# A fused three-layer block on eight cores: the first chunk of tokens and the first two chunks of value weights in two parts each

**Trace summary.** How to read it: one execution, slowest core, us unless ns; L and a number is a source line. 1 busy time by engine, 2 the same in 40 slices (tenths; PEclk the granted TensorE clock), 3 DMA queues, 4 the chain that set the end, 5 groups by cost and what they waited for, 6 DMA issues and landing times.

```text
span 475.9 us, 7168 instructions; the slowest of 8 cores (472.6 to 475.9 us)
## 1 busy us (share of the span) xinstructions
PE 453.5 (95%) x2806; PEld 393.4 (83%) x2806; DVE 211.8 (44%) x395; ACT 219.8 (46%) x394; POOL 182.6 (38%) x114
## 2 busy tenths in 40 slices
PE   0999999999999999889999999999999999998997
PEld 0788878877788778668898899999999998787785
DVE  1994354445554466457633434333333221634322
ACT  2970563633425645678321555444444742335600
POOL 0003023303324105576810529998888720011300
DMA  7970444132023022210833655555555699960001
GB/s 144 294 240 0 131 158 155 49 129 90 0 69 110 0 90 95 79 55 9 259 114 85 201 177 176 179 178 179 180 186 193 181 301 339 340 251 12 1 0 46
DMA packets 21882, 65.13 MB, mean 137 GB/s; under 512 B 3164, under 2 KB 6876, under 8 KB 21848
## 3 DMA queue, kind: packets, MB, share of 16 engines
q1 hardware_dynamic: 21848, 64.67, 42.7%
HBM read 62.04 MB, written 0.52 MB: 131 GB/s over the span
## 4 chain that ended last, share of the span: by engine, by line
PE 89%; DVE 4%; ACT 3%; DMA 2%; issue 1%; SPq 0%; DVEq 0%; ACTq 0%
PE ps L1674 14%; PE ps L1675 14%; PE ps L1676 14%; PE ps L2044 10%; PE ps L2139 8%; PE ps L1903 6%; PE ps L1881 3%; PE ps L1702 3%; PE ps L1732 3%; PE ps L1718 2%; DMA weights_in_a<-in_w 2%; PE ps L2124 1%; PE ps L2208 1%; PE ps L1686 1%; PE ps L1753 1%
## 5 line engine op out<-in xcount | busy, mean ns | idle before, releaser
L478 POOL TENSOR_TENSOR weights_a<-weights_in_a,weights_a 128x1024 fp32r<-128x1024 f32 x44 | 105.0, 2397 | 123.4 <-ACT weights_a L626 123.1
L1675 PE MATMUL ps<-xl,weights_a 128*128 128x258 f32 (+3 forms) x376 | 111.7, 297 | 0.0
L1675 PEld LDWEIGHTS ps<-xl,weights_a 128*128 128x128 f32 x376 | 71.2, 189 | 1.5
L1674 PE MATMUL ps<-xh,weights_a 128*128 128x258 f32 (+3 forms) x200 | 64.2, 321 | 0.9 <-DVE h_split L1168 0.9
L1676 PE MATMUL ps<-xh,weights_a 128*128 128x258 f32 (+3 forms) x200 | 61.9, 309 | 0.0
L626 ACT ACTIVATE weights_a<-weights_in_a 128x1024 fp32r<-128x1024 f32 x44 | 46.1, 1055 | 30.1 <-DMA weights_in_a<-in_w 30.1
L1674 PE MATMUL ps<-xl,weights_a 128*128 128x258 f32 (+1 forms) x176 | 50.0, 284 | 0.0
L1676 PE MATMUL ps<-xl,weights_a 128*128 128x258 f32 (+1 forms) x176 | 49.5, 281 | 0.0
L1113 DVE TENSOR_TENSOR split_a<-ps,split_a 128x512 fp32r<-128x512 f32 (+1 forms) x32 | 21.0, 656 | 59.0 <-ACT split_a L645 59.0
L2044 PE MATMUL ps<-weights_a,xh 128*128 128x512 f32 x128 | 34.9, 404 | 12.3 <-ACT weights_a L752 12.3
L1674 PEld LDWEIGHTS ps<-xh,weights_a 128*128 128x128 f32 x200 | 37.7, 188 | 8.1 <-issue 6.7
(11 more groups left out here) (272 smaller groups left out, 939.9 us busy)
## 6 DMA issues: line engine op xcount, KB each, us to landing
weights_in_a<-in_w SPq DMA_DIRECT2D x70, 512.0 KB, 4.4
weights_in_b<-in_w SPq DMA_DIRECT2D x20, 512.0 KB, 4.5
xin<-in_x SPq DMA_DIRECT2D x8, 512.0 KB, 9.2
weights_in_c<-in_w SPq DMA_DIRECT2D x8, 512.0 KB, 10.1
weights_in_a<-in_w SPq DMA_DIRECT2D x16, 128.0 KB, 8.0
vback<-vtok SPq DMA_DIRECT2D x4, 448.0 KB, 3.5
xs<-in_x SPq DMA_DIRECT2D x1, 1032.0 KB, 9.6
weights_in_e<-in_w SPq DMA_DIRECT2D x2, 512.0 KB, 14.4
```

The lines of the kernel that those rows point to most:

```text
L478: pool.tensor_tensor(wlo[s][:, :, :], wraw[s][:, :, :], whf[s][:, :, :], ALU.subtract).then_inc(sig(f"w_lo{s}"), 1)
L1674: pe.matmul(dst, whi[s][:, k, :], a, start=(n == 0), stop=False)
L1675: pe.matmul(dst, whi[s][:, k, :], z, start=False, stop=False)
```

**Starting point.**

| what | before |
|---|---|
| time, median of 3 (lowest to highest) | 478.19 us (477.79 to 478.51) |
| time of the profiled execution | 477.67 us |
| its span, slowest core | 475.9 us |
| spans of the 8 cores | 472.6 to 475.9 us |
| TensorE matmuls busy | 453.5 us, 95% |
| VectorE / ScalarE / GpSimd busy | 44% / 46% / 38% |
| TensorE's share of the chain that ended last | 89% |
| first matmul starts at | 12.29 us |

**Reference program.**

```python
def rmsnorm(x, g):
    xf = x.astype(jnp.float32)
    y = xf * lax.rsqrt(jnp.mean(xf * xf, axis=-1, keepdims=True) + EPS)
    return (y * g.astype(jnp.float32)).astype(x.dtype)

# first_block: x is 1 x 1024 x 1024, float32; sb_v is 512 of the output columns
h = rmsnorm(x, norm_g[l])
proj = jnp.einsum('bsd,de->bse', h, w_in[l])
(pool_v, pool_gate, sb_q, sb_k, sb_v, sb_gate,
 mem_q, mem_gate) = jnp.split(proj, split_points, axis=-1)
...
y_sb = stick_breaking_attention(heads(sb_q), heads(sb_k), heads(sb_v)).reshape(B, S, SB_WIDTH)
```

**Change tried.** Tokens of chunk 0 are brought as two transfers of 512 tokens, each rounded and given its low half by itself. The value weights of chunks 0 and 1 are brought chunk by chunk (eight transfers of 128x128 in place of four of 128x256) and rounded chunk by chunk. The order in the queue is tokens 0 first half, weights 0, tokens 0 second half, weights 1, tokens 1. ScalarE and VectorE follow this order. TensorE waits at j = 4 of chunk 0 for the second half of the tokens. The other chunks stay as they are, with their counts moved by one.

```diff
@@ -388,8 +388,14 @@
                     sy.dma_start(raw[s][:, m, :, :].rearrange("p k m -> p (k m)"), wall[b + m])\
                         .then_inc(sig(f"pair_in{s}"), 16)
 
-            def tokens(k):
-                sy.dma_start(xin[:, k, :], xT[:, k, :]).then_inc(sig(f"x_in{k}"), 16)
+            def tokens(k, part=slice(0, S)):
+                done = "x_rest" if part.start else f"x_in{k}"
+                sy.dma_start(xin[:, k, part], xT[:, k, part]).then_inc(sig(done), 16)
+
+            def first_weights(k):
+
+                for p in range(PAIRS):
+                    sy.dma_start(values[2][:, p, k, :], wall[B_V[p]][:, P * k:P * k + P]).then_inc(sig(f"v_first{k}"), 16)
 
             def value_weights(q):
 
@@ -410,8 +416,11 @@
                     sy.dma_start(dst[0:1, 1:2], vtok[P - 1:P, 0:1, :]).then_inc(sig(f"v_back{n}"), 16)
 
             sy.dma_start(vec[:, :], vecs).then_inc(sig("vec_in"), 16)
-            tokens(0)
-            value_weights(0)
+
+            tokens(0, slice(0, HALF))
+            first_weights(0)
+            tokens(0, slice(HALF, S))
+            first_weights(1)
             tokens(1)
             value_weights(1)
             tokens(2)
@@ -751,6 +760,16 @@
                 sc.wait_ge(sig(f"v_in{q}"), 16 * PAIRS)
                 sc.activation(values[0][:, :, ks, :], values[2][:, :, ks, :], ACT.Copy).then_inc(sig("wv_hi"), 1)
 
+            def first_weights_hi(k):
+
+                sc.wait_ge(sig(f"v_first{k}"), 16 * PAIRS)
+                sc.activation(values[0][:, :, k, :], values[2][:, :, k, :], ACT.Copy).then_inc(sig("wv_hi"), 1)
+
+            def first_tokens_hi(a):
+                part = slice(HALF * a, HALF * a + HALF)
+                sc.wait_ge(sig("x_rest" if a else "x_in0"), 16)
+                sc.activation(xh[:, 0, part], xin[:, 0, part], ACT.Copy, scale=vec[:, V_G1:V_G1 + 1]).then_inc(sig("xh_hi"), 1)
+
             def tokens_hi(k):
                 sc.wait_ge(sig(f"x_in{k}"), 16)
                 sc.activation(xh[:, k, :], xin[:, k, :], ACT.Copy, scale=vec[:, V_G1 + k:V_G1 + k + 1])\
@@ -780,10 +799,13 @@
 
             sc.preload_act_table_set("natural_log_exp_and_others")
             sc.wait_ge(sig("vec_in"), 16)
+            first_tokens_hi(0)
+            first_weights_hi(0)
+            first_tokens_hi(1)
+            first_weights_hi(1)
             for k in range(KC):
-                tokens_hi(k)
-                if k == 0:
-                    value_weights_hi(0)
+                if k:
+                    tokens_hi(k)
                 tokens_square(k)
                 if k % 2 and k < KC - 1:
                     value_weights_hi(k // 2 + 1)
@@ -1269,14 +1291,19 @@
 
             def value_weights_lo(q):
                 ks = slice(2 * q, 2 * q + 2)
-                ve.wait_ge(sig("wv_hi"), q + 1)
+                ve.wait_ge(sig("wv_hi"), q + 2)
                 ve.tensor_tensor(values[1][:, :, ks, :], values[2][:, :, ks, :], values[3][:, :, ks, :], ALU.subtract)\
                     .then_inc(sig("wv_lo"), 1)
 
-            def tokens_lo(k):
-                ve.wait_ge(sig("xh_hi"), k + 1)
-                ve.scalar_tensor_tensor(xl[:, k, :], xin[:, k, :], vec[:, V_G1 + k:V_G1 + k + 1], xh.bitcast(F32)[:, k, :],
-                                        ALU.mult, ALU.subtract).then_inc(sig("xh_lo"), 1)
+            def first_weights_lo(k):
+                ve.wait_ge(sig("wv_hi"), k + 1)
+                ve.tensor_tensor(values[1][:, :, k, :], values[2][:, :, k, :], values[3][:, :, k, :], ALU.subtract)\
+                    .then_inc(sig("wv_lo"), 1)
+
+            def tokens_lo(k, part=slice(0, S), turn=0):
+                ve.wait_ge(sig("xh_hi"), turn or k + 2)
+                ve.scalar_tensor_tensor(xl[:, k, part], xin[:, k, part], vec[:, V_G1 + k:V_G1 + k + 1],
+                                        xh.bitcast(F32)[:, k, part], ALU.mult, ALU.subtract).then_inc(sig("xh_lo"), 1)
 
             def tokens_sum(k):
 
@@ -1300,12 +1327,13 @@
                                        vst.bitcast(F32)[:, :, j, 0:64], ALU.subtract), f"v{j}")
 
             ve.wait_ge(sig("vec_in"), 16)
-            for k in range(KC):
+            tokens_lo(0, slice(0, HALF), 1)
+            first_weights_lo(0)
+            tokens_lo(0, slice(HALF, S), 2)
+            first_weights_lo(1)
+            for k in range(1, KC):
                 tokens_lo(k)
-                if k == 0:
-                    value_weights_lo(0)
-                else:
-                    tokens_sum(k)
+                tokens_sum(k)
                 if k % 2 and k < KC - 1:
                     value_weights_lo(k // 2 + 1)
             ve.wait_ge(sig("sq_used"), KC - 1)
@@ -2045,12 +2073,15 @@
 
             for k in range(KC):
                 for part in range(3):
+                    weights_turn = k + 1 if k < 2 else k // 2 + 2
                     if part == 0:
-                        pe.wait_ge(sig("wv_hi"), k // 2 + 1)
-                        pe.wait_ge(sig("xh_hi"), k + 1)
+                        pe.wait_ge(sig("wv_hi"), weights_turn)
+                        pe.wait_ge(sig("xh_hi"), k + 2 if k else 1)
                     else:
-                        pe.wait_ge(*((sig("xh_lo"), k + 1) if part == 1 else (sig("wv_lo"), k // 2 + 1)))
+                        pe.wait_ge(*((sig("xh_lo"), k + 2 if k else 1) if part == 1 else (sig("wv_lo"), weights_turn)))
                     for j in range(6):
+                        if k == 0 and j == 4 and part < 2:
+                            pe.wait_ge(sig(("xh_hi", "xh_lo")[part]), 2)
                         ins = value_steps(j, f"v{j}", part, k, k + part == 0, (k, part) == (KC - 1, 2))
                         if (k, part) == (KC - 1, 2):
                             filled(ins, f"v{j}")
```

**Forecast.** The prediction took TensorE's idle time before its first matmul as the bound: a start 3.6 us earlier, less 0.3 us for chunk 1, gives 3.3 us, so 478.2 - 3.3 = 474.9 us, range 473.8 to 476.8.

**After the run.** The kernel needs nearly the same time, 0.30% less.

| | before | after |
|---|---|---|
| time, median (of 21 executions each) | 478.52 us | 476.81 us |
| ratio after / before, 95% interval | | 0.9970, 0.9959 to 0.9981 |
| span of the profiled execution, slowest core | 475.9 us (core 2) | 476.4 us (core 1) |
| spans of the 8 cores | 472.6 to 475.9 us | 472.5 to 476.4 us |
| first matmul, profiled core / mean of the 8 | 12.29 / 10.16 us | 7.66 / 7.57 us |

The change gains 0.30% (0.19 to 0.41%), 1.4 us of 478.5. In some executions one or more cores ran at a lower mean granted clock (0.982 or less in place of 0.989 to 1) and the kernel, whichever it was, took about 4 us or more longer; the ratios leave out some of these, and the spans compared under "The experiments" leave out all of them.

The account below looks back on a forecast made before the run.

Parts of the forecast that it names:

- What bounds the stage: First 20 us: TensorE stands idle until 12.29 us, waiting for the first value weights; then 144 matmuls run without a wait.
- an earlier end of the stage comes through to the end of the kernel: After the value projection: TensorE releases all later work, so an earlier start should reach the end almost whole.
- The first matmul 3.6 us earlier, at 8.7 us: Kernel start: half the tokens and one chunk's weights land at 7.5 to 8.5 us, rounding takes about 0.6 us.
- The base of that gain: First matmul before the change: 12.29 us, with weights landing at about 11.1 us and 1.06 us of rounding.
- The rest can keep up, 0.3 us taken off for chunk 1: Chunks 1 and 2: their data still come in time; chunk 1 is tight behind four more issues, costing 0.3 us.
- the margins from the old timeline: Low halves: chunk 1 done at 15.5 us, needed at about 16.3 us; chunk 2 at 19.1 us, needed at 20.5 us.
- The slow beginning stays as it was: First twelve matmuls: they take 5.3 us, against 2.88 us for twelve later ones, unchanged and only moved earlier.
- The sum: Whole kernel: a gain of 3.3 us, from 478.2 to 474.9 us.
- The way to the other side: First transfers: cost by pieces, weights land at about 11 us anyway, chunk 1 some 2 us later; about 479.5 us; slower 0.04.

**Why the prediction was only half right.**

The main cause of the small gain: the transfers behind the split ones came later than before, above all the tokens of chunk 1, which landed 1.8 to 3.0 us later (12.45 and 13.69 us against 10.69 us in the mean of eight cores), so that TensorE started earlier and then waited. In the mean of eight cores it started 2.6 us earlier (7.57 against 10.16 us), and reached the end of the value projection 0.3 us earlier (44.78 against 45.05 us); a second trace of the changed kernel gave 2.2 and 0.9 us. Over nine executions beside 23 of the kernel before, the mean span of the cores was 1.3 us shorter. With the transfers of tokens 1 to 3 left out in both kernels, 3.0 us of 3.6 us were left at the same place, and 2.9 us in the mean span. With the changed transfers kept, but TensorE's start put back to 10.2 us, the stage ended at 44.98 us and the mean span was that of the kernel before: 2.3 to 2.65 us of later start cost 1.2 us.

- **What bounds the stage.** The prediction took TensorE's idle time ahead of the first matmul as the bound. Right for the kernel before: no core waited afterwards. In the changed kernel it is supply: the chain of waits goes through the transfer of the tokens of chunk 2 up to 20 us. That an earlier end of the stage comes through to the end of the kernel was right: in nine of ten traces 428.8 to 429.7 us followed it in the mean of the cores.
- **The first matmul 3.6 us earlier, at 8.7 us.** The mechanism was right and the transfers were faster than feared: 7.66 us on the slowest core after, 4.6 us earlier than the slowest core before.
- **The base of that gain.** The 12.29 us came from one core, whose weights landed latest; the other seven started at 9.2 to 10.5 us. So 3.6 us was the gain of the latest core: from 12.29 to 8.58 us, and to 8.89 us in the second trace. The mean gain at the start was 2.6 and 2.2 us. How much of the miss lies here is not shown; the slowest core sets the time, and some core was as late in another trace of the kernel before with fewer transfers (12.42 us).
- **The rest can keep up, 0.3 us taken off for chunk 1.** This is the step that failed: the mechanism was named, the term was mis-sized. TensorE's waits came to 3.2 us on the profiled core, and to 1.96 and 0.87 us in the mean of the cores in the two traces. The prediction read the margins from the old timeline, 0.8 us for chunk 1 and 1.4 us for chunk 2, and held the landing times nearly fixed, though it named four further issues. They are five ahead of the tokens of chunk 1, as these come behind two transfers of tokens and not one. SyncE needs 0.46 us for an issue, and tokens 1 were issued at 5.90 in place of 3.55 us. Their rounding began 1.4 to 2.6 us later in the mean, that of tokens 2 by 2.2 to 3.2 us. On the profiled core TensorE waited 2.20 and 0.99 us.
- **The slow beginning stays as it was.** It nearly did: the first twelve matmuls took 4.6 us on that core (5.3 us before), and six matmuls right after the wait took 1.63 us, against 1.52 us right before it.
- **The sum.** 3.3 us were forecast and 1.4 us (0.9 to 2.0) measured. On the slowest cores of the two traces: 4.6 us earlier at the start, stage 2.9 us longer (38.25 against 35.35 us), 1.7 us earlier at its end. That this is near 1.4 us is chance: they are two different cores, and their whole spans were 475.9 us before and 476.4 us after. The mean spans over many executions carry the comparison.
- **The way to the other side,** a cost by pieces and not by bytes that makes the first weights as late as before, did not happen: on the profiled core they were there by 6.98 us. Its second half, chunk 1 coming some 2 us later, did happen, but pieces of the old size do not prevent it: with such pieces in eight transfers cut across the partitions, tokens 1 were rounded as late, at 14.1 us.

What stays open: tokens 1 were issued 2.35 us later and landed 1.8 to 3.0 us later, and over all kernels tried the landing follows the issue. With four issues moved to another engine they were issued at 4.0 us and landed at 11.71 us, but in that run other data were late instead, so the delay is tied to the issuing in one queue, and not taken apart further. Why the transfers ran at only 116 to 166 GB/s in the mean of each microsecond from 10 to 13 us in the changed kernel (150 to 201 GB/s in its second trace, 206 to 290 GB/s before), with the DMA engines busy for 74% or more of it on every core, is not explained; nor is it shown why both halves of the change together delay the rounding of tokens 1 by 1.4 to 2.6 us, where the tokens in halves alone cost 0.3 us and the weights chunk by chunk alone 0.8 us. The weights alone, with 2.0 us (1.6 to 2.3) off the mean span against 1.3 us (0.9 to 1.7) for the whole change, look like the better change; the two were timed on different chips.

**What to carry to other kernels.**

Splitting the first transfers brings the first matmul forward, but each further issue puts off the issue of everything behind it in the same queue, here by 0.46 us; so the gain has to be checked at the second and third piece of work, with their landing times moved by the added issues, and not only at the first. When TensorE starts earlier by x, each later deadline comes x earlier and its data come later: both eat the same margin. When two splits are made at once, try each alone: here one of them alone seems to have gained more than both, 2.0 us against 1.3 us off the mean span. With eight cores, read the first landing on all of them; the slowest core of one profile can be 2 us off its neighbours. Where the time of the slowest core scatters too much to tell a microsecond, the mean span of all cores over many executions tells it, here to within 0.4 us.

**What the runs showed of the hardware.**

- Issuing a transfer over 128 partitions took SyncE 0.46 us at first, whether of 64 KB, 128 KB or 512 KB (four in 1.85 us); 64 KB over 64 partitions in pieces of 1 KB took 0.61 us (eight in 4.91 us). From about 9 us on in the changed kernel, and from about 4 us on in the kernel before, four took 2 to 6.5 us; what held them is not shown. By estimate, transfers of 64 KB issued every 0.46 us put about 142 GB/s (65.5 KB in 0.46 us) into the queue.
- Pieces of 512 B were no obstacle for the first weights: with whole tokens ahead of them, the first 256 KB in such pieces were rounded from 6.3 to 7.8 us on, and all 512 KB had landed by 7.6 to 8.6 us on the eight cores, where the 512 KB in pieces of 1 KB landed at 8.0 to 11.2 us.
- TensorE's wait of 2.20 us in the first 16 us did not slow TensorE's matmuls afterwards (six in 1.63 us right after it, 1.52 us before it).
- The same transfers, in one execution, landed 2 us or more apart on different cores: the first weights of the kernel before were rounded from 8.05 us on on one core, and from 11.18 us on on another.
